# Trainium2: q and k by feature multiplied with both halves of X in one 512-column product, and a VectorE sum of the two results

## The chip, the cores and the metric

One core of one Trainium2 chip runs the whole kernel. The metric is the time on the device in microseconds (us): 742.98 us in the median of three runs (742.56 to 743.75).

## What is computed

Three layers on 256 tokens (S) of width 1024, all in float32. Layer one: two attentions of 8 heads each side by side (a forgetting attention and a banded one), an output projection, a layer norm, a convolutional feed-forward block (2816 features, doubled) and a norm. Layer two: a retention with 4 heads (keys and queries of 256 features, rotated) beside an attention over latents with 8 heads, an output projection and a norm. Layer three: a causal attention with 16 heads (q and k rotated), a gate, an output projection and a norm. Cut to what the change touches:

```python
proj = x @ w_in                                   # layer one
q_a, k_a, v_a, f_a, q_b, k_b, v_b = jnp.split(proj, SPLITS, axis=-1)
...
h = x @ w_in                                      # layer three (layer two likewise, with retnet_rotate)
q, k, v, g = _split(h, ODD_SPLITS)
q = rope(_heads(q, MOBA_HEADS), pos)
k = rope(_heads(k, MOBA_HEADS), pos)
```

## The kernel before

**Chunks and units.** The weights are cut into 232 units, mostly 128 x 1024 values. One unit is loaded by SyncE's DMA queue into one of 5 raw buffers. ScalarE rounds it to `w_hi` (L1303) and VectorE takes the remainder `w_lo` (L1514); six ring slots hold the pairs. A float32 product is made of three rounded ones: hi x hi, hi x lo, lo x hi. The activations lie transposed in `X`, for each of the 8 tiles of 128 features first the 256 high parts and then the 256 low ones, next to each other. Several units make a chunk (function `chunks`, L68), and a chunk's result lies in PSUM banks 0 to 3 until it is evacuated. Banks 4 to 7 belong to attention.

**Kinds of chunks.** In a chunk of kind F (L1001) the weight tile is stationary, and `three` (L953 to L957) issues three products of 256 columns for each of the 8 tiles. Two units share one bank of 512 columns. Kind W (L1008), so far used for the feed-forward block alone, issues for each tile one product of `w_hi` with all 512 columns of `X`, high and low (L1012), and one of `w_lo` with the 256 high columns (L1013). The sum over its two halves of columns has to be made afterwards, and each unit takes a whole bank. PE runs each unit in two halves of 4 tiles. A half of F is 12 matmuls and a half of W is 8.

**What holds a bank.** `at` (L180 to L191) gives each chunk its banks in turn, aligned to its width, and notes in `before` which chunk held each. The first matmul of a chunk waits until the holders are evacuated (`chunk_waits`, L807).

**Evacuation.** Layer one's q and k (chunks kA0, qA0, kA1, qA1, kB0, qB0 of two units, kB10, qB10, kB11, qB11 of one) are copied by ScalarE (`copy_feat`, L1343 to L1347). The q and k of retention (rk0 to rq3) and of layer three (mk00, mq00, mk01, mq01, mk10, mq10, mk11, mq11) are rotated by VectorE straight from PSUM (`rope`, L1523). With width 64 that is a shuffle, a product with the cosine, which frees the bank, a product with the sine, and a sum. With width 256 it is five smaller steps.

**Order.** The function `plan` (L260) writes one list of steps, `ORDER`, and every engine walks it and does its own part of each step, strictly in that order. Attention runs in the background: a step of it is put between the halves of the chunks. For four heads at a time these are `scores` (PE, L1077), `soft` (VectorE, L1669 and L1670), `exp` (ScalarE, L1393 and L1395), `norm` (VectorE, L1677 to L1680), `pt` (three transposes on PE, L1120, which wait for the `norm` of their head) and `pv` (PE, L1140). The head's number stands in brackets here: pt(32) is the transpose of head 32 of the list of 40 jobs. `evac(c)` stands behind the last half of chunk c. The output projections of the three layers are the chunks out1, out2 and out3. rv0 to rv3, mv0, mv1, vA and vB are values, and mg and mgt are gates.

Of the kernel before, what the change touches and what calls it, by code (L numbers as in the profile page):

```python
# [18 lines left out]
ALU = mybir.AluOpType  # L19
ACT = mybir.ActivationFunctionType  # L20
# [47 lines left out]
def chunks():  # L68
# [10 lines left out]


    def feat(name, c0, s, half):
        add(f"{name}{half}", "F", 2, "X", k8, "act", ("copy_feat", name[0], s, 2 * half, 2),
            ("w_in", None, cols(c0 + 256 * half, 256)))

    add("f", "F", 1, "X", k8, "dve", ("forget",), ("w_in", None, cols(FA, 8)), m=8)
# [7 lines left out]
    add("vB", "A", 4, "X", k8, "act", ("copy_tok", 1), ("w_in", None, cols(VB, 512)))  # L93
    for unit in (2, 3):
        for name, c0 in (("k", KB), ("q", QB)):
            add(f"{name}B1{unit - 2}", "F", 1, "X", k8, "act", ("copy_feat", name, 1, unit, 1),
                ("w_in", None, cols(c0 + P * unit, P)))
    add("out1", "B", 8, "S", k8, "dve", ("norm", 0), ("w_out", k8, None))
    add("up01", "A", 4, "X", k8, "act", ("up_tok",),
# [21 lines left out]

    def ret_qk(r):
        for name, c0 in (("k", RK), ("q", RQ)):
            add(f"r{name}{r}", "F", 2, "X", k8, "dve", ("rope", name, 1 - r // 2, 2 * (r % 2), 256),
                ("w_in_even", None, [c0 + 256 * r + c for c in even_perm]), after_job=24 * (r // 2))

    def ret_v(r):
# [28 lines left out]

    def moba_qk(half, a):
        for name, c0 in (("k", 1024), ("q", 0)):
            add(f"m{name}{half}{a}", "F", 2, "X", k8, "dve", ("rope", name, 1 - half, 2 * a, 64),
                ("w_in_odd", None, [c0 + 512 * half + 256 * a + 64 * h + i for h in range(4) for i in turn_perm]), after_ret=4)  # L160

    def moba_gate(half, a):
# [13 lines left out]
    add("out3", "B", 8, "S", k8, "dve", ("norm", 3), ("w_out_odd", k8, None), at=2)  # L176


    width = dict(F=1, W=2, A=2, B=4, Q1=4, Q2=4)
    at, held, n_act, n_dve, u = 0, [None] * 4, 0, 0, 0  # L180
    for c, ch in enumerate(out):
        w = width[ch["kind"]]
        if ch.get("in_job"):
            ch["bank"], ch["before"] = 4, {}
        else:
            at = ch.get("at", (at + w - 1) // w * w % 4)
            banks = [bank_of(at, x) for x in range(w)]
            ch["bank"], ch["before"] = at, {b: held[b] for b in banks if held[b] is not None}
            for b in banks:
                held[b] = c  # L190
            at = (at + w) % 4  # L191
        ch["u0"] = u
        u += ch["n"]
        if ch["who"] == "act":
            n_act += 1
        else:
            n_dve += 1
        ch["count"] = n_act if ch["who"] == "act" else n_dve
# [471 lines left out]
def build(nc, t):  # L670
    with ExitStack() as ctx:
# [280 lines left out]
        def _(pe):  # L952
# [19 lines left out]
            def mm(step):  # L972
# [8 lines left out]
                if kind in ("Q1", "Q2"):  # L981
                    if part == 0:
                        chunk_waits(pe, c, (2 * i, 2 * i + 1))
                elif i == 0 and kind == "B":
                    chunk_waits(pe, c, [bank_of(b0, 2 * part + x) for x in (0, 1)])
                elif i == 0 and ch.get("by_token"):
                    chunk_waits(pe, c, (b0 + part,))
                elif i == 0 and part == 0:
                    chunk_waits(pe, c, range(b0, b0 + (2 if kind in ("A", "W") else 1)))
                if u == 1 and part == 0:  # L990
                    pe.wait_ge(half_lo, 1)
                elif u == 1 or part == 0:
# [300 lines left out]
        def _(act):  # L1293
# [31 lines left out]
            def evac(c):  # L1325
# [3 lines left out]
                if ch.get("beside"):  # L1329
# [2 lines left out]
                        last = nc.scalar.activation(halves_of(c)[a:a + HD, :], acc[b:b + HD, b0, 0:S], ACT.Copy)  # L1332
                    last.then_inc(kpe_turned, 1)
                    return
                if kind in ("rope", "norm"):
                    return
                if kind in ("mla_q", "mla_kv"):
                    act.wait_ge(w_used, ch["u0"] + 1)
# [1 line left out]
                    wait_acc(act, c)  # L1340
                if kind != "conv":
                    after_waits(act, ch)
                if kind == "copy_feat":  # L1343
                    _, which, s, first, units = e
                    dst = (qT if which == "q" else kT)[s][:, first:first + units, :]
                    nc.scalar.activation(dst, acc[:, b0, 0:units * S].rearrange("p (a s) -> p a s", a=units), ACT.Copy)\
                        .then_inc(evac_act, 1)  # L1347
                elif kind == "up_tok":
                    nc.scalar.activation(rot[:, :, :], acc[:, b0:b0 + 2, :], ACT.Copy).then_inc(evac_act, 1)
                elif kind == "ret_v":  # L1350
                    nc.scalar.activation(ret_values(e[1])[0], acc[:, b0:b0 + 2, :], ACT.Copy).then_inc(rv_hi, 1)
# [144 lines left out]
        def _(dve):  # L1496
# [26 lines left out]
            def rope(c):  # L1523
# [8 lines left out]
                if ch.get("beside"):  # L1532
                    dve.wait_ge(kpe_turned, 1)
                    both = halves_of(c)
                    nc.vector.tensor_tensor(both, both, acc[:, ch["bank"], 0:S], ALU.add).then_inc(evac_dve, 1)
                    dve.wait_ge(evac_dve, ch["count"])
                    x = both.unsqueeze(1)
                if ch["evac"][0] == "mla_q":
                    dve.wait_ge(qn_copied, 1 + ch["evac"][1])
                wide = rope_width(c) == 256  # L1540
                cos = tab[:, 0, int(wide), :].unsqueeze(1).to_broadcast([P, nt, S])
                if wide:
                    sin = tab[:, 1, 1, :]
                    nc.vector.tensor_tensor(part[:, 0, :], x[:, 1, :], sin, ALU.mult)
                    nc.vector.tensor_tensor(part[:, 1, :], x[:, 0, :], sin, ALU.mult)
                else:
                    nc.vector.stream_shuffle(part, x, [i ^ 16 for i in range(32)])
                turned = nc.vector.tensor_tensor(out, x, cos, ALU.mult)
                if ch.get("beside"):
                    link(turned)  # L1550
                else:
                    turned.then_inc(evac_dve, 1)
# [20 lines left out]
            def evac(c):  # L1573
# [7 lines left out]
                    after_waits(dve, ch)  # L1581
                if kind in ("rope", "mla_q"):
                    rope(c)
                elif kind == "gate" and len(e) == 3:
                    dve.wait_ge(th_done, GATE.index(c) + 1)
                    g = gateT[:, e[1], 2 * e[2]:2 * e[2] + 2, :]
# [398 lines left out]
```

## Time and profile before

| | |
|---|---|
| median of three runs | 742.98 us |
| the profiled execution, its own time | 743.13 us |
| its span, first to last instruction | 741.3 us |
| TensorE (PE) busy | 729.9 us, 98% |
| VectorE (DVE) busy | 546.6 us, 74% |
| ScalarE (ACT) busy | 395.7 us, 53% |
| mean granted TensorE clock | 0.996 of full speed |
| chain that ended last | PE 92%, DMA 3%, DVE 2% |

PE counts as busy while any matmul is under way. Matmuls overlap, so the mean duration of one says little. What one costs is the distance from its start to the start of the next. DVE is the engine that the added sums run on; its share is a mean over stages between 60% and 98%.

### The profile page before, as it was taken

Reading aid. Unit: us, or ns where it says so; the run is one execution under the profiler, and the core shown is the slowest. Engines: PE = TensorE matmul, PEld = TensorE weight load, DVE = VectorE, ACT = ScalarE, POOL = GpSimd, SP = SyncE. Lnnn points to the kernel's source line nnn. Section 1 sums busy time; section 2 is a strip of 40 time slices with the busy share of each in tenths; the row PEclk is TensorE's granted clock in tenths of the full one; section 3 lists DMA queues with packets and bytes.
Section 4 is the critical chain, followed back from the end, with each engine's and each line's share of the span. In section 5 each row is a group of like instructions: output and inputs, shape, how many; then the busy total and the mean of one; then the engine's idle time right before and its main releaser. Section 6 shows DMA issues by size and latency. Waiting matters only on the chain.

```text
span 741.3 us, 11927 instructions
## 1 busy us (share of the span) xinstructions
PE 729.9 (98%) x4436; PEld 637.6 (86%) x4436; DVE 546.6 (74%) x953; ACT 395.7 (53%) x646; POOL 44.6 (6%) x57
## 2 busy tenths in 40 slices
PE   8999999999999999999999999999999999999995
PEld 7898877888888888789999888988888879999884
DVE  4766677799999855768776558966674587879665
ACT  5576671787777665067544544343444424555640
POOL 0000001021111200100000000000000010000002
PEclk9999999999999999999999999999999999999998
DMA  8864372567565596255445443553576616544512
GB/s 297 283 241 142 117 245 94 171 198 243 191 196 165 171 326 215 94 193 193 140 155 175 145 137 114 191 182 132 178 280 195 220 43 233 166 134 151 200 34 80
DMA packets 37193, 130.87 MB, mean 177 GB/s; under 512 B 4296, under 2 KB 4688, under 8 KB 37008
## 3 DMA queue, kind: packets, MB, share of 16 engines
q1 hardware_dynamic: 35136, 124.04, 49.6%
q0 software_dynamic: 1552, 5.51, 2.4%
q8 instruction: 36, 0.59, 0.3%
q10 hardware_dynamic: 448, 0.56, 0.2%
q14 instruction: 21, 0.17, 0.1%
HBM read 129.03 MB, written 1.06 MB: 175 GB/s over the span
## 4 chain that ended last, share of the span: by engine, by line
PE 92%; DMA 3%; DVE 2%; ACT 1%; issue 1%; DVEq 0%; SPq 0%; POOL 0%; POOLq 0%; ACTq 0%
PE acc L955 23%; PE acc L957 22%; PE acc L956 22%; PE acc L1012 10%; PE acc L1013 5%; PE acc L1120 2%; PE acc L1140 2%; PE acc L1110 1%; PE acc L1159 1%; PE acc L1077 1%; DMA raw<-in_w 1%; PE acc L1172 1%; DMA ryb<-cum 1%; DVE w_lo L1514 1%; DMA res<-in_x 1%
## 5 line engine op out<-in xcount | busy, mean ns | idle before, releaser
L1514 DVE TENSOR_TENSOR w_lo<-raw,w_hi 128x1024 fp32r<-128x1024 f32 (+1 forms) x218 | 260.0, 1212 | 69.1 <-ACT w_hi L1303 66.5
L1303 ACT ACTIVATE w_hi<-raw 128x1024 fp32r<-128x1024 f32 (+1 forms) x218 | 223.9, 1046 | 75.1 <-PE acc L957 61.3
L955 PE MATMUL acc<-X,w_hi 128*128 128x256 f32 (+1 forms) x520 | 149.8, 288 | 0.0
L957 PE MATMUL acc<-X,w_lo 128*128 128x256 f32 (+1 forms) x520 | 147.1, 283 | 0.0
L956 PE MATMUL acc<-X,w_hi 128*128 128x256 f32 (+1 forms) x520 | 147.0, 283 | 0.0
L1012 PE MATMUL acc<-X,w_hi 128*128 128x512 f32 x320 | 111.2, 392 | 0.0
L955 PE MATMUL acc<-w_hi,S_hi 128*128 128x512 f32 x256 | 101.3, 396 | 0.0
L955 PEld LDWEIGHTS acc<-X,w_hi 128*128 128x128 f32 (+1 forms) x520 | 98.8, 190 | 2.4 <-issue 1.7
L956 PE MATMUL acc<-w_lo,S_hi 128*128 128x512 f32 x256 | 99.8, 390 | 0.0
L957 PE MATMUL acc<-w_hi,S_lo 128*128 128x512 f32 x256 | 99.8, 390 | 0.0
L956 PEld LDWEIGHTS acc<-X,w_hi 128*128 128x128 f32 (+1 forms) x520 | 98.8, 190 | 0.5
L957 PEld LDWEIGHTS acc<-X,w_lo 128*128 128x128 f32 (+1 forms) x520 | 98.7, 190 | 0.2
L1013 PE MATMUL acc<-X,w_lo 128*128 128x256 f32 x320 | 89.6, 280 | 0.0
L1012 PEld LDWEIGHTS acc<-X,w_hi 128*128 128x128 f32 x320 | 59.9, 187 | 13.2
L955 PE MATMUL acc<-w_hi,X 128*128 128x512 f32 x176 | 70.6, 401 | 0.0
L957 PE MATMUL acc<-w_hi,X 128*128 128x512 f32 x176 | 68.8, 391 | 0.0
L956 PE MATMUL acc<-w_lo,X 128*128 128x512 f32 x176 | 68.7, 390 | 0.0
L1013 PEld LDWEIGHTS acc<-X,w_lo 128*128 128x128 f32 x320 | 60.5, 189 | 0.0
L955 PEld LDWEIGHTS acc<-w_hi,S_hi 128*128 128x128 f32 x256 | 48.1, 188 | 10.7 <-issue 0.8
L957 PEld LDWEIGHTS acc<-w_hi,S_lo 128*128 128x128 f32 x256 | 48.1, 188 | 10.3
L956 PEld LDWEIGHTS acc<-w_lo,S_hi 128*128 128x128 f32 x256 | 48.1, 188 | 9.3
L957 PEld LDWEIGHTS acc<-w_hi,X 128*128 128x128 f32 x176 | 33.0, 188 | 7.1
(224 smaller groups left out, 973.9 us busy)
## 6 DMA issues: line engine op xcount, KB each, us to landing
raw<-in_w SPq DMA_DIRECT2D x227, 512.0 KB, 4.2
gate<-in_ln_gain POOLq DMA_DIRECT2D x4, 512.0 KB, 4.1
gate<-in_ln_bias POOLq DMA_DIRECT2D x4, 512.0 KB, 5.3
raw<-in_w SPq DMA_DIRECT2D x4, 256.0 KB, 3.3
gate<-in_bias SPq DMA_DIRECT2D x1, 1024.0 KB, 7.8
out<-res SPq DMA_DIRECT2D x4, 256.0 KB, 2.1
res<-in_x SPq DMA_DIRECT2D x3, 256.0 KB, 5.0
rot<-cum POOLq DMA_DIRECT2D x1, 512.0 KB, 4.5
```

What stands on the lines that cost most here:

```text
L955: nc.tensor.matmul(out, a_hi, b_hi, start=start, stop=False)
L956: nc.tensor.matmul(out, a_hi, b_lo, start=False, stop=False)
L957: return nc.tensor.matmul(out, a_lo, b_hi, start=False, stop=stop)
L1012: nc.tensor.matmul(acc[:, b0 + i, :], wh[:, w], X[:, k, :, :], start=k == 0, stop=False)
L1013: last = nc.tensor.matmul(acc[:, b0 + i, 0:S], wl[:, w], X_hi[:, k, :], start=False, stop=k == KT - 1)
L1077: last = nc.tensor.matmul(logits(j)[tt], qT[s][rows, h // 2, tt * P:(tt + 1) * P], kT[s][rows, h // 2, 0:nk], start=True, stop=True)
L1110: last[i] = nc.tensor.matmul(dst, a, b, start=first, stop=final)
L1120: last = nc.tensor.transpose(job[:, pt_bank(j), b * P:(b + 1) * P], probs(j)[:, b * P:(b + 1) * P], ident)
L1140: last = nc.tensor.matmul(out_of(j, i)[i % 2 * HD:(i % 2 + 1) * HD, q0:q0 + n], vv[s][:, tt, v], ptbuf(j + i)[:, b0:b0 + n], start=tt == 0 ...
L1159: last = nc.tensor.transpose(out[:, i * P:(i + 1) * P], res[:, tt, k * P:(k + 1) * P], ident)
L1303: nc.scalar.activation(home(u, "hi")[:, 0:n], raw[:, u % RAW, 0:n], ACT.Copy).then_inc(hi_done, 1)
L1514: nc.vector.tensor_tensor(home(u, "lo")[:, 0:n], raw[:, u % RAW, 0:n], home(u, "hi")[:, 0:n].bitcast(F32), ALU.subtract).then_inc(lo_done, 1)
```

## The change

Kind F becomes kind W for all 22 chunks of q and k by feature in the three layers: 48 units. The table entries say what evacuates each of them.

```diff
     def feat(name, c0, s, half):
-        add(f"{name}{half}", "F", 2, "X", k8, "act", ("copy_feat", name[0], s, 2 * half, 2),
+        add(f"{name}{half}", "W", 2, "X", k8, "dve", ("sum_feat", name[0], s, 2 * half, 2),
...
-            add(f"{name}B1{unit - 2}", "F", 1, "X", k8, "act", ("copy_feat", name, 1, unit, 1),
+            add(f"{name}B1{unit - 2}", "W", 1, "X", k8, "dve", ("sum_feat", name, 1, unit, 1),
...
-            add(f"r{name}{r}", "F", 2, "X", k8, "dve", ("rope", name, 1 - r // 2, 2 * (r % 2), 256),
+            add(f"r{name}{r}", "W", 2, "X", k8, "dve", ("rope", name, 1 - r // 2, 2 * (r % 2), 256),
...
-            add(f"m{name}{half}{a}", "F", 2, "X", k8, "dve", ("rope", name, 1 - half, 2 * a, 64),
+            add(f"m{name}{half}{a}", "W", 2, "X", k8, "dve", ("rope", name, 1 - half, 2 * a, 64),
...
-    width = dict(F=1, W=2, A=2, B=4, Q1=4, Q2=4)
+    width = dict(F=1, A=2, B=4, Q1=4, Q2=4)
...
-        w = width[ch["kind"]]
+        w = ch["n"] if ch["kind"] == "W" else width[ch["kind"]]
...
-                if kind == "copy_feat":
-                    _, which, s, first, units = e
-                    dst = (qT if which == "q" else kT)[s][:, first:first + units, :]
-                    nc.scalar.activation(dst, acc[:, b0, 0:units * S].rearrange("p (a s) -> p a s", a=units), ACT.Copy)\
-                        .then_inc(evac_act, 1)
...
+                if ch["kind"] == "W":
+                    halves = acc[:, bank:bank + 2, :].rearrange("p a (x s) -> p a s x", x=2)
+                    nc.vector.tensor_reduce(out, halves, AX_X, ALU.add).then_inc(evac_dve, 1)
+                    dve.wait_ge(evac_dve, ch["count"])
+                    x = out
...
-                    nc.vector.stream_shuffle(part, x, [i ^ 16 for i in range(32)])
+                    read = nc.vector.stream_shuffle(part, x, [i ^ 16 for i in range(32)])
+                if ch["kind"] == "W":
+                    link(read)
                 turned = nc.vector.tensor_tensor(out, x, cos, ALU.mult)
-                if ch.get("beside"):
+                if ch.get("beside") or ch["kind"] == "W":
                     link(turned)
...
+                elif kind == "sum_feat":
+                    _, which, s, first, units = e
+                    dst = (qT if which == "q" else kT)[s][:, first:first + units, :]
+                    halves = acc[:, b0:b0 + units, :].rearrange("p a (x s) -> p a s x", x=2)
+                    nc.vector.tensor_reduce(dst, halves, AX_X, ALU.add).then_inc(evac_dve, 1)
```

PE has 384 matmuls of 256 columns less (three become two in each of 384 tiles) and 384 of the rest have 512 columns. ScalarE loses 10 copies. VectorE gains 22 sums, of 1024 values to 512 per partition (18 of them) or of 512 to 256 (4). In the rotations the sum comes first and frees the banks, and every later step works in place on the result in SBUF, with a wait between them. Each chunk of two units now holds two banks and not one, so two such chunks fill the four banks, and `before` names other chunks: kB11 and qB11 hold the first two banks that out1 takes (before, kB10 and qB10 did), rq1 holds the bank that mg10 takes (before, rk1), and kA0 holds those of vA. The list `ORDER` itself is the same.

VectorE where layer three's last q chunk, mq11, is evacuated ahead of head 32's `norm`, before:

```order
L1547 STREAM_SHUFFLE rtmp<-acc 128x512 [waits ry_done,w_used]
L1548 TENSOR_TENSOR qT<-acc,tab 128x512
L1558 TENSOR_TENSOR rtmp<-rtmp,tab 128x512 [waits evac_dve]
L1559 TENSOR_TENSOR qT<-qT,rtmp 128x512 [waits dve_chain]
L1694 SCALAR_TENSOR_TENSOR ryb<-acc,gate 128x512 [waits y_lo,evac_dve,o_ready]
L1677 RECIPROCAL small<-small 128x2 [waits exp_done]
L1679 TENSOR_SCALAR pr<-pr,small 128x128 [waits dve_chain]
L1680 TENSOR_SCALAR pr<-pr,small 128x256
```

and now:

```order
L1535 TENSOR_REDUCE qT<-acc 128x512 [waits ry_done,w_used]
L1547 STREAM_SHUFFLE rtmp<-qT 128x512 [waits evac_dve]
L1550 TENSOR_TENSOR qT<-qT,tab 128x512 [waits dve_chain]
L1560 TENSOR_TENSOR rtmp<-rtmp,tab 128x512 [waits dve_chain]
L1561 TENSOR_TENSOR qT<-qT,rtmp 128x512 [waits dve_chain]
L1701 SCALAR_TENSOR_TENSOR ryb<-acc,gate 128x512 [waits y_lo,evac_dve,o_ready]
L1684 RECIPROCAL small<-small 128x2 [waits exp_done]
L1686 TENSOR_SCALAR pr<-pr,small 128x128 [waits dve_chain]
L1687 TENSOR_SCALAR pr<-pr,small 128x256
```

One instruction and one wait are added ahead of the `norm`; nothing changes its place.

VectorE in layer one, between the last step of `soft(3)` and `norm(0)`, before:

```order
L1670 ISA pr,small<-acc,rot 128x256
L1670 ISA small 128x1
L1514 TENSOR_TENSOR w_lo<-raw,w_hi 128x1024 [waits w_used,hi_done]
L1669 ISA peT,small<-acc,tab 128x128 [waits sc_ready]
L1669 ISA small 128x1
L1670 ISA peT,small<-acc,rot 128x256
L1670 ISA small 128x1
L1677 RECIPROCAL small<-small 128x2 [waits exp_done]
```

and now:

```order
L1509 TENSOR_TENSOR w_lo<-raw,w_hi 128x1024 [waits w_used,hi_done]
L1676 ISA peT,small<-acc,tab 128x128 [waits sc_ready]
L1676 ISA small 128x1
L1677 ISA peT,small<-acc,rot 128x256
L1677 ISA small 128x1
L1590 TENSOR_REDUCE kT<-acc 128x512 [waits w_used]
L1684 RECIPROCAL small<-small 128x2 [waits exp_done]
```

The sum of kA1 has come between them; before, ScalarE copied that chunk.

VectorE at the end of layer one's q and k, with the sums of kB11 and qB11, now:

```order
L1709 TENSOR_TENSOR S_lo<-acc,S_hi 128x512 [waits y_hi]
L1590 TENSOR_REDUCE kT<-acc 128x256 [waits w_used]
L1684 RECIPROCAL small<-small 128x2 [waits exp_done]
L1686 TENSOR_SCALAR pr<-pr,small 128x128 [waits dve_chain]
L1687 TENSOR_SCALAR pr<-pr,small 128x256
L1509 TENSOR_TENSOR w_lo<-raw,w_hi 128x1024 [waits w_used,hi_done]
L1590 TENSOR_REDUCE qT<-acc 128x256 [waits w_used]
L1676 ISA peT,small<-acc,gate 128x128 [waits pt_ready,sc_ready]
```

Before, the same stretch had neither of the two sums:

```order
L1702 TENSOR_TENSOR S_lo<-acc,S_hi 128x512 [waits y_hi]
L1677 RECIPROCAL small<-small 128x2 [waits exp_done]
L1679 TENSOR_SCALAR pr<-pr,small 128x128 [waits dve_chain]
L1680 TENSOR_SCALAR pr<-pr,small 128x256
L1514 TENSOR_TENSOR w_lo<-raw,w_hi 128x1024 [waits w_used,hi_done]
L1669 ISA peT,small<-acc,gate 128x128 [waits pt_ready,sc_ready]
```

The second of them, qB11's, is the one that the first matmul of out1 waits for.

## Rows read from the trace of the kernel before

**Rows 1.** The page: busy us of each engine (share of the span) xinstructions.

```profile
PE 729.9 (98%) x4436; PEld 637.6 (86%) x4436; DVE 546.6 (74%) x953; ACT 395.7 (53%) x646; POOL 44.6 (6%) x57
```

**Rows 2.** Windows: us, busy us (count) of PE, PEld, DVE, ACT, POOL, clock, DMA.

```profile
464.00:482.00 18.00, 18.00 (x151) 17.87 (x150) 17.28 (x28) 7.35 (x8) 0.00 (x0) 1.00 0.59 199
...
660.00:681.00 21.00, 21.00 (x184) 20.03 (x183) 20.41 (x50) 10.59 (x24) 0.00 (x0) 1.00 0.39 136
```

**Rows 3.** Timeline of PE: start us, us, operation; kind F, 60 matmuls apart.

```profile
14.88 0.28 PE L955 MATMUL acc<-X,w_hi 128*128 128x256 f32 x1
...
22.09 0.28 PE L955 MATMUL acc<-X,w_hi 128*128 128x256 f32 x1
```

**Rows 4.** Timeline of PE in the feed-forward block: kind W, 57 pairs apart.

```profile
159.94 0.39 PE L1012 MATMUL acc<-X,w_hi 128*128 128x512 f32 x1
...
179.70 0.39 PE L1012 MATMUL acc<-X,w_hi 128*128 128x512 f32 x1
```

**Rows 5.** Instructions by line and shape, on VectorE: count, busy us, mean ns, idle.

```profile
L1742 DVE BATCH_NORM_STATS2 small<-res 128x6 f32<-128x512 f32 x16 | 11.1, 695 | 0.5
L1548 DVE TENSOR_TENSOR kT<-acc,tab 128x512 f32<-128x512 f32 x8 | 5.4, 679 | 0.0
L1596 DVE TENSOR_TENSOR S_lo<-acc,S_hi 128x1024 fp32r<-128x1024 f32 x4 | 4.9, 1223 | 5.4 <-ACT S_hi L1351 5.4
```

**Rows 6.** Timeline of VectorE around mk10: the steps of one rotation.

```profile
659.77 0.74 DVE L1547 STREAM_SHUFFLE rtmp<-acc 128x512 f32<-128x512 f32 x1
660.40 0.67 DVE L1548 TENSOR_TENSOR kT<-acc,tab 128x512 f32<-128x512 f32 x1
661.11 0.69 DVE L1558 TENSOR_TENSOR rtmp<-rtmp,tab 128x512 f32<-128x512 f32 x1
```

**Rows 7.** Timeline of VectorE in layer one: norm(0), a split, the end of norm(1).

```profile
43.46 0.16 DVE L1677 RECIPROCAL small<-small 128x2 f32<-128x2 f32 x1
...
43.86 0.35 DVE L1680 TENSOR_SCALAR pr<-pr,small 128x256 f32<-128x256 f32 x1
44.96 1.23 DVE L1514 TENSOR_TENSOR w_lo<-raw,w_hi 128x1024 fp32r<-128x1024 f32 x1 [0.75 <-ACT w_hi L1303]
...
46.49 0.35 DVE L1680 TENSOR_SCALAR pr<-pr,small 128x256 f32<-128x256 f32 x1
```

**Rows 8.** Timeline of PE: pt(0) and pt(1).

```profile
44.77 0.49 PE L1120 MATMUL acc<-cst,pr 128*128 128x128 f32 x3
...
46.90 0.55 PE L1120 MATMUL acc<-cst,pr 128*128 128x128 f32 x3 [0.21 <-DVE pr L1680]
```

**Rows 9.** Timeline after qB11: a split on VectorE, out1's first matmul.

```profile
94.17 1.23 DVE L1514 TENSOR_TENSOR w_lo<-raw,w_hi 128x1024 fp32r<-128x1024 f32 x1
...
94.81 0.40 PE L955 MATMUL acc<-w_hi,S_hi 128*128 128x512 f32 x1
```

**Rows 10.** Timeline at rq1's end: its last matmul, mg10's first, VectorE's first step on rq1.

```profile
386.55 0.28 PE L957 MATMUL acc<-X,w_lo 128*128 128x256 f32 x1
386.67 0.28 PE L955 MATMUL acc<-X,w_hi 128*128 128x256 f32 x1
...
386.87 0.43 DVE L1544 TENSOR_TENSOR rtmp<-acc,tab 128x256 f32<-128x256 f32 x1 [1.34 <-PE acc L957]
```

**Rows 11.** Timeline in retention: VectorE's first step on rk3; rv2's first matmul.

```profile
476.47 0.42 DVE L1544 TENSOR_TENSOR rtmp<-acc,tab 128x256 f32<-128x256 f32 x1
...
481.30 0.40 PE L955 MATMUL acc<-w_hi,X 128*128 128x512 f32 x1
```

**Rows 12.** Timeline of layer three: mk10's and mq11's rotation, norm(32)'s end, pt(32).

```profile
659.77 0.01 DVE L1547 LOAD_MASK_SELECT rtmp<-acc  x1 [1.34 <-PE acc L957]
...
681.49 0.01 DVE L1547 LOAD_MASK_SELECT rtmp<-acc  x1 [0.72 <-PE acc L957]
...
685.16 0.35 DVE L1680 TENSOR_SCALAR pr<-pr,small 128x256 f32<-128x256 f32 x1
...
686.75 0.49 PE L1120 MATMUL acc<-cst,pr 128*128 128x128 f32 x3
```

More of the change, by code:

```diff
@@ L988, in mm @@
                 elif i == 0 and part == 0:
-                    chunk_waits(pe, c, range(b0, b0 + (2 if kind in ("A", "W") else 1)))
+                    chunk_waits(pe, c, range(b0, b0 + (2 if kind == "A" else ch["n"] if kind == "W" else 1)))
                 if u == 1 and part == 0:
@@ L1334, in evac @@
                     return
-                if kind in ("rope", "norm"):
+                if kind in ("rope", "norm", "sum_feat"):
                     return
@@ L1342, in evac @@
                     after_waits(act, ch)
-                if kind == "copy_feat":
-                    _, which, s, first, units = e
-                    dst = (qT if which == "q" else kT)[s][:, first:first + units, :]
-                    nc.scalar.activation(dst, acc[:, b0, 0:units * S].rearrange("p (a s) -> p a s", a=units), ACT.Copy)\
-                        .then_inc(evac_act, 1)
-                elif kind == "up_tok":
+                if kind == "up_tok":
                     nc.scalar.activation(rot[:, :, :], acc[:, b0:b0 + 2, :], ACT.Copy).then_inc(evac_act, 1)
@@ L1544, in rope @@
                     nc.vector.tensor_tensor(part[:, 0, :], x[:, 1, :], sin, ALU.mult)
-                    nc.vector.tensor_tensor(part[:, 1, :], x[:, 0, :], sin, ALU.mult)
+                    read = nc.vector.tensor_tensor(part[:, 1, :], x[:, 0, :], sin, ALU.mult)
                 else:
-                    nc.vector.stream_shuffle(part, x, [i ^ 16 for i in range(32)])
+                    read = nc.vector.stream_shuffle(part, x, [i ^ 16 for i in range(32)])
+                if ch["kind"] == "W":
+                    link(read)
                 turned = nc.vector.tensor_tensor(out, x, cos, ALU.mult)
-                if ch.get("beside"):
+                if ch.get("beside") or ch["kind"] == "W":
                     link(turned)
```

## The prediction

> **What bounds the kernel now.** I read the page first: PE is busy for 98% of the span, VectorE for 74% [rows 1]. So a PE that issues faster should shorten the kernel one for one. The shares hide two things, though, so I went to the windows next: where q and k of layer three and the later part of retention's are made, VectorE has nothing to spare, 20.41 us of 21 and 17.28 of 18 [rows 2]. The change adds work to just that engine there. Then came the timelines, for the distances between matmuls and for each place where PE takes something that VectorE has made. The reader is to see there how early it is ready.
>
> **What PE gains.** A mean matmul duration is no price, since matmuls overlap. In kind F 60 matmuls take 22.09 - 14.88 = 7.21 us, so three of them, one weight tile, take 0.360 us [rows 3]. In kind W 57 pairs take 179.70 - 159.94 = 19.76 us, 0.347 us for a tile [rows 4]. The columns are the same (768), and only one start of a matmul in three is saved: 0.0138 us a tile, 0.055 us a half. With 48 units of 8 tiles that makes 384 x 0.0138 = **5.3 us less**, if nothing waits. I take it whole.
> The Trainium skill ("TensorE: Matmul & The Clock Gate", section Back-to-back issue gap) gives the distance as N/2.4 + 2.5 ns, by which a tile saves one times 2.5 ns and the kernel, as an estimate, 1.0 us in place of 5.3. The rows show distances some 10 ns longer for each matmul than that formula, and the sum goes by the rows.
>
> **What the sum on VectorE costs.** No reduction of this shape is in the trace. Two bounds: 0.68 us, if the 512 values written set it, as in a product from PSUM with 512 results; and 2.3 us, if reading with a jump of 256 values halves the rate: 1.22 us as for 1024 values from PSUM, and once more what 1024 values take, 2 x (1.223 - 0.679) = 1.09 us [rows 5]. The nearest row is the statistics operation, which reads 512 values, writes 6 and takes 0.695 us [rows 5]: what is read sets the time. So I take the 1.22 us of 1024 values read, and 0.68 us for the four sums of 512.
> In a rotation there is a wait more, too. Of steps without a wait the second starts 0.63 us after one of 0.74 begins (overlap 0.11); after a wait it starts 0.71 us after one of 0.67 (0.04 later than its end) [rows 6]. So the added wait costs about 0.14 us, and the sum ahead of it 1.25: **1.39 us for each rotation**. In layer one no wait follows, and the next step overlaps: 1.14 us. What ScalarE is relieved of (10 copies) I cost at nothing; it is 53% busy [rows 1].
>
> **Where that reaches PE.** I follow how far PE stands ahead (-) of its old schedule or behind (+).
>
> *Layer one, pt(1).* PE took pt(1) at 46.90, directly after norm(1) ended at 46.49 + 0.35 = 46.84 [rows 7, 8]. So this chain set the time already. The sum of kA1 now stands ahead of norm(0), which ended at 44.21: it ends at 45.35. The split behind it, which had waited 0.75 us until 44.96, starts 0.39 us later, and so norm(1) ends at 47.23. PE's lead of 14 halves (0.8 us) is gone, and it stands at **+0.4** instead. (vA's wait for kA0's sum, just before, is swallowed by this one.)
>
> *Layer one, out1.* The 17 halves that follow bring -0.9, to -0.5. Then out1's first matmul, at 94.81 before [rows 9], waits for qB11's sum. On VectorE that stands behind the sum of kB11 (0.62) and a split that ended at 95.40 [rows 9]: 95.40 + 0.62 + 0.68 = 96.70, less the 0.5 by which all of this comes earlier, is 96.2. PE goes on at **+1.4**. Behind the waiting matmul stand scores(14) and all of out1.
>
> *Layer two, mg10.* 16 halves of rk0 to rq1 bring -0.9. But mg10, which is F still and has no PE step between it and rq1, now takes a bank of rq1. Before, it started 0.12 us after rq1's last matmul, at 386.67; VectorE could begin on rq1 at 386.87 after 1.34 us of idling [rows 10], so it isn't late. 386.87 + 1.22 + 0.05 = 388.14 is a stall of 1.47 us. Stage: **+0.6**.
>
> *Layer two, rk2 to rq3.* -0.9 again. VectorE is full here [rows 2] and falls behind by 1.39 us for each rotation. The tightest place is rv2, which takes rk3's banks: their sum ends at 476.47 + 2 x 1.39 + 1.22 = 480.47, and PE arrives at 481.30 - 0.88 = 480.42 [rows 11]. Within 0.1 us nothing is lost: **-0.8**.
>
> *Layer three.* 20 halves from mk00 to mk10 bring -1.1. At mk10 VectorE had idled for 1.34 us, so it starts there on time [rows 12]. From there to mq11 it has no idle time but 0.72 us, and gets three rotations' extra, 3 x 1.39 = 4.17. It begins on mq11 at 681.49 - 0.72 + 4.17 = 684.94, needs 1.39 more there, and from the old start to the end of norm(32) 685.51 - 681.49 = 4.02 [rows 12]: norm(32) ends at 690.35. PE took pt(32) at 686.75 with 1.24 us to spare [rows 12]; now it stands there 3.6 us later than before, against the schedule at mk10. The 12 halves between are lost in that wait. Stage: **+2.5**. The splits, which PE also needs, run several units ahead and are not what PE meets first.
>
> **Sum.** 1.4 + 0.6 - 0.8 + 2.5 = +3.7 us. On the profiled execution's 743.13 us that gives 746.8. It lies 0.15 above the median of the runs, so against that: **746.7 us, 0.5% slower**. Put otherwise: 5.3 us are gained and 9.0 lost in waits.
>
> **The rivals.**
> *Faster.* VectorE's delay doesn't reach PE through the long chains, pt(1) and pt(32), which rest on delays added up over several chunks. Only two waits then remain, at mg10 (1.5) and, for qB11's sum alone, 0.3 + 0.68, 1.0 at out1. 743.0 - 5.3 + 2.5 = **740.2 us**. For it speaks that PE is busy throughout and that VectorE has 26% over the whole; against it, that no idle time stands in that stretch [rows 2, 12]. It decides if norm(32) ends less than 2 us late.
> *Same.* The sum costs 0.68 us and not 1.22. Each sum takes 0.54 us less: pt(1) comes at +0.0, out1 at about +0.4, the mg10 stage is +0.05, retention -0.9, layer three 2.5 - 4 x 0.54 = +0.35. That makes **742.9 us**. The statistics row speaks against it [rows 5].
> *Much slower.* The jumping read halves the rate, 1.09 us more for each sum of 1024 values and half of that for 512. On top of my sum, layer one takes 1.1 more at pt(1) and 2 x 0.55 at out1, and mg10 takes 1.1. Retention misses its 0.1 us of play by up to 3 such sums less what is spare, about 3.0; layer three takes 4 x 1.09 at pt(32), since the chain from mk10 is unbroken. 3.7 + 2.2 + 1.1 + 3.0 + 4.4 = 14.4: **757 us**. No operation in the trace reads PSUM with such a jump, so nothing speaks against it but that all of VectorE's rates so far go by count. The Trainium skill ("SBUF — State Buffer", section Door 1: The DMA port swizzle) has it that PSUM is read in lines of two float32 values and that scattered access slows matmuls; whether VectorE's reads too, no run here shows.
>
> **How the numbers follow.** Chances: my sum 0.60, faster 0.17 (in it 0.03 for nearly the full gain, 738), same 0.12, much slower 0.11. The likeliest time is 746.7; its own range, 744.5 to 750.0, takes in sums from 1.1 to 1.5 us and a stall more or less. The range for 8 in 10 reaches down to the faster rival and up part of the way to the much slower one: 740.0 to 752.5. What this kernel's measurement tells from no change is 0.2%, 1.5 us. Under 741.5: 0.18; between: 0.13; over 744.5: 0.69.
>
> **What would show it.** In the changed kernel's profile: PE's instructions fewer by 384; distances of 0.347 us a tile; 18 sums of 1.22 us and 4 of 0.68; PE idle before mg10 for 1.5 us and before out1 for nearly 2, both released by the sum's line; before pt(32) for 3 to 4 us, released by the `norm`'s product (the line that was L1680). It would be wrong if the wait before pt(32) is under 1 us or isn't there, if the sums take over 1.5 us or under 0.9, or if the split line releases PE, which I cost at nothing.

## The result, and the profile after

| | before | after |
|---|---|---|
| median | 742.77 us | 753.27 us (752.15 to 755.69) |
| profiled execution, its own time | 743.13 us | 752.32 us |

The column before has four executions; the 742.98 us at the top of this document is the median of three of them. The ratio is 1.0142, with a 95% interval of 1.0125 to 1.0158: **slower by 1.4%**. The forecast was 746.7 us, 0.5% slower, with a range up to 752.5. The direction was right. The loss is nearly three times as large, and the result lies 0.8 us outside the range.

The page of the changed kernel, the same line as in [rows 1], and the windows of [rows 2]:

```profile
PE 728.8 (97%) x4052; PEld 615.8 (82%) x4052; DVE 575.2 (77%) x979; ACT 391.2 (52%) x636; POOL 44.5 (6%) x57
```

```profile
464.00:482.00 18.00, 18.00 (x107) 15.60 (x106) 17.76 (x24) 7.34 (x8) 0.00 (x0) 1.00 0.36 121
660.00:681.00 21.00, 20.60 (x136) 17.18 (x135) 19.84 (x39) 8.28 (x16) 0.00 (x0) 1.00 0.42 138
```

PE has its 384 instructions less. VectorE has 28.6 us and 26 instructions more. That is one sum for each chunk, and the chunks are 26, not 22 as written above: 10 in layer one, 8 in retention, 8 in layer three. So 22 sums have 1024 values to read and 4 have 512, where the prediction counts 18 and 4. The 48 units are right, and no time in its sum rests on the number of chunks. In retention it now fills 17.76 us of 18, as the prediction feared, and no wait comes of it there.

What a sum costs, from the groups by line and shape (count, busy us, mean ns, idle before it):

```profile
L1535 DVE TENSOR_REDUCE kT<-acc 128x512 f32<-128x1024 f32 x8 | 9.8, 1219 | 1.9 <-PE acc L1013 1.9
L1535 DVE TENSOR_REDUCE qT<-acc 128x512 f32<-128x1024 f32 x8 | 9.7, 1217 | 0.0
...
L1590 DVE TENSOR_REDUCE kT<-acc 128x512 f32<-128x1024 f32 x3 | 3.6, 1217 | 0.1
...
L1590 DVE TENSOR_REDUCE kT<-acc 128x256 f32<-128x512 f32 x2 | 1.4, 686 | 0.2 <-PE acc L1013 0.2
```

The groups left out have three more large ones and two more small ones (qT in layer one). 1.22 and 0.69 us: both were predicted to within 0.01 us, so the rivals "same" (0.68 for the large one) and "much slower" (2.3) are out at once.

PE's waits of the changed kernel, by engine and line (us in total, times, longest):

```profile
PE acc L1120 <- DVE pr L1687: 3.9, 2, 3.2
PE acc L955 <- DVE gate L1594: 2.3, 1, 2.3
PE acc L955 <- DVE qT L1535: 1.7, 1, 1.7
PE acc L955 <- DVE qT L1590: 1.6, 1, 1.6
...
PE acc L955 <- DVE kT L1590: 0.5, 1, 0.5
PE acc L1077 <- DVE qT L1561: 0.4, 1, 0.4
```

L1120's 3.9 us are 3.2 at pt(32) and 0.76 at pt(0). That makes four large waits. Three were forecast: pt(32) (L1120, 3.2 us), mg10 (the sum in a rotation, L1535) and out1 (the sum of layer one, L1590). **The fourth, 2.3 us on a gate's line, is nowhere in the prediction.** These are the places in order of time.

Layer one, early: vA's first matmul and pt(0).

```profile
22.60 0.50 PE L955 MATMUL acc<-w_hi,X 128*128 128x512 f32 x1 [0.54 <-DVE kT L1590]
44.70 0.55 PE L1120 MATMUL acc<-cst,pr 128*128 128x128 f32 x3 [0.76 <-DVE pr L1687]
```

vA waits for kA0's sum, and the sum of kA1 ahead of norm(0) makes PE wait at pt(0), one place before the pt(1) of the prediction. At pt(1) itself PE now has no wait. Counted from f, PE is 0.45 us behind its old schedule after the first of these, 1.20 at pt(0) and 0.86 at pt(1); the prediction had 0.4 at pt(1).

Layer one, around out1. Timeline of PE, then of VectorE:

```profile
93.80 0.28 PE L1013 MATMUL acc<-X,w_lo 128*128 128x256 f32 x1
95.64 0.50 PE L955 MATMUL acc<-w_hi,S_hi 128*128 128x512 f32 x1 [1.56 <-DVE qT L1590]
```

```profile
93.77 1.22 DVE L1509 TENSOR_TENSOR w_lo<-raw,w_hi 128x1024 fp32r<-128x1024 f32 x1
94.90 0.68 DVE L1590 TENSOR_REDUCE qT<-acc 128x256 f32<-128x512 f32 x1
```

As forecast: qB11's sum stands behind a split [rows 9], and out1's first matmul waits for it.

Layer two, rq1 and mg10, against [rows 10]:

```profile
385.29 0.40 PE L1012 MATMUL acc<-X,w_hi 128*128 128x512 f32 x1
...
386.70 0.40 PE L1012 MATMUL acc<-X,w_hi 128*128 128x512 f32 x1
386.94 0.28 PE L1013 MATMUL acc<-X,w_lo 128*128 128x256 f32 x1
388.91 0.39 PE L955 MATMUL acc<-X,w_hi 128*128 128x256 f32 x1 [1.69 <-DVE qT L1535]
```

```profile
385.37 2.35 DVE L1509 TENSOR_TENSOR w_lo<-raw,w_hi 128x1024 fp32r<-128x1024 f32 x2
387.64 1.22 DVE L1535 TENSOR_REDUCE qT<-acc 128x512 f32<-128x1024 f32 x1
```

Before, VectorE had idled 1.34 us when rq1 came [rows 10]. Now it is still at two splits, and the sum starts some 0.4 us after it could.

The first two PE rows of that fence are four weight tiles apart: (386.70 - 385.29) / 4 = 0.353 us a tile, 1.41 us a half. The prediction had 0.347 [rows 4].

Layer three, from mq11 to pt(32), against [rows 12]:

```profile
688.07 0.39 PE L957 MATMUL acc<-w_hi,X 128*128 128x512 f32 x1
691.64 0.55 PE L1120 MATMUL acc<-cst,pr 128*128 128x128 f32 x3 [3.19 <-DVE pr L1687]
```

```profile
686.15 1.22 DVE L1535 TENSOR_REDUCE qT<-acc 128x512 f32<-128x1024 f32 x1
687.42 0.01 DVE L1547 LOAD_MASK_SELECT rtmp<-qT  x1
687.42 0.73 DVE L1547 STREAM_SHUFFLE rtmp<-qT 128x512 f32<-128x512 f32 x1
688.19 0.69 DVE L1550 TENSOR_TENSOR qT<-qT,tab 128x512 f32<-128x512 f32 x1
...
691.24 0.35 DVE L1687 TENSOR_SCALAR pr<-pr,small 128x256 f32<-128x256 f32 x1
```

From the sum's start to the shuffle's 1.27 us, and from there to the next step 0.77 where it was 0.63 [rows 6]: 1.41 us more for a rotation, 1.39 predicted. PE starts mk10 1.42 us later than before and pt(32) 4.89 later: the wait takes 3.47 us of schedule, 3.6 predicted.

And out3, at which the prediction did not look:

```profile
713.18 0.29 PE L957 MATMUL acc<-X,w_lo 128*128 128x256 f32 x1
713.30 0.49 PE L1120 MATMUL acc<-cst,pr 128*128 128x128 f32 x3
716.13 0.50 PE L955 MATMUL acc<-w_hi,S_hi 128*128 128x512 f32 x1 [2.34 <-DVE gate L1594]
```

```profile
713.61 1.22 DVE L1509 TENSOR_TENSOR w_lo<-raw,w_hi 128x1024 fp32r<-128x1024 f32 x1
...
714.93 0.29 DVE L1686 TENSOR_SCALAR peT<-peT,small 128x128 f32<-128x128 f32 x1
715.13 0.35 DVE L1687 TENSOR_SCALAR peT<-peT,small 128x256 f32<-128x256 f32 x1
715.40 0.68 DVE L1594 SCALAR_TENSOR_TENSOR gate<-gate,acc 128x512 f32<-128x512 f32 x1
```

mgt11's last matmul starts at 713.18. Its gate comes on VectorE only at 715.40, behind the norms of jobs 36 to 39 and their splits. The plan sets out3 to begin at bank 2. Before, banks 2 and 3 had been held by mv1, which ScalarE had copied long ago. With two-bank chunks the allocation has moved on by two: banks 2 and 3 now belong to mgt10 and mgt11, the two chunks just before. The windows behind that wait (the column after POOL's is the granted clock):

```profile
714.00:716.00 2.00, 0.00 (x0) 0.00 (x0) 1.96 (x5) 0.81 (x2) 0.00 (x0) 1.00 0.21 84
...
717.00:719.00 2.00, 2.00 (x9) 1.57 (x8) 0.00 (x0) 0.26 (x1) 0.00 (x0) 0.58 0.00 0
719.00:721.00 2.00, 2.00 (x7) 1.52 (x6) 0.00 (x0) 0.23 (x1) 0.00 (x0) 0.56 0.00 0
721.00:723.00 2.00, 2.00 (x14) 1.69 (x13) 0.08 (x1) 1.44 (x2) 0.00 (x0) 1.00 0.00 0
```

From 717 to 721 us PE gets little more than half of its clock, mostly the 1.2 GHz level. Nothing like it is in the kernel before, apart from the last microseconds, when PE has finished. From out3's first matmul to pt(38) PE loses another 1.6 us.

The profiled executions by stage (how much later each place starts in the changed kernel):

| place | later by | this stage | predicted |
|---|---|---|---|
| f, the first chunk | -1.27 | | |
| up to rv0 (layer one, out1) | +0.88 | +2.15 | +1.4 |
| mg10 | +2.24 | +1.36 | +0.6 |
| mv0 (rk2 to rq3 in it) | +2.04 | -0.20 | -0.8 |
| pt(32) | +4.89 | +2.85 | +2.5 |
| out3 | +7.62 | +2.73 | 0 |
| pt(38), behind the low clock | +9.21 | +1.59 | 0 |

Of out3's 2.73 us, 0.15 arise between pt(32) and pt(36), and 2.58 in the wait itself.

The -1.27 is no gain of the change. In the other profiled runs below, f starts 0.5 to 1.4 us earlier than in the profile of before, those without a change near it too. Counted from f to the end, the changed kernel's profiled execution takes 10.5 us longer; the two executions as a whole differ by 9.2.

### The profile page after: what moved, and what is told of

Read it like the earlier page. It is cut to its first block, busy times and chain, and to the rows that moved or that the text cites. A ratio compares the mean times of both kernels' runs of the same rounds, so it can differ in the third digit from the quotient of the medians.

```text
span 750.5 us, 11174 instructions
## 1 busy us (share of the span) xinstructions
PE 728.8 (97%) x4052; PEld 615.8 (82%) x4052; DVE 575.2 (77%) x979; ACT 391.2 (52%) x636; POOL 44.5 (6%) x57
## 4 chain that ended last, share of the span: by engine, by line
PE 83%; DVE 10%; DMA 3%; issue 2%; ACT 1%; DVEq 0%; SPq 0%; POOL 0%; ACTq 0%; POOLq 0%
PE acc L955 17%; PE acc L957 17%; PE acc L956 17%; PE acc L1012 16%; PE acc L1013 8%; DVE w_lo L1509 3%; PE acc L1120 1%; PE acc L1140 1%; PE acc L1110 1%; PE acc L1077 1%; PE acc L1159 1%; DMA raw<-in_w 1%; PE acc L1172 1%; DMA res<-in_x 1%; DMA ryb<-cum 1%
## 5 line engine op out<-in xcount | busy, mean ns | idle before, releaser
L1012 PE MATMUL acc<-X,w_hi 128*128 128x512 f32 x704 | 249.7, 397 | 0.0
L1013 PE MATMUL acc<-X,w_lo 128*128 128x256 f32 x704 | 197.1, 280 | 0.0
L1012 PEld LDWEIGHTS acc<-X,w_hi 128*128 128x128 f32 x704 | 132.0, 187 | 30.6 <-issue 1.3
L1013 PEld LDWEIGHTS acc<-X,w_lo 128*128 128x128 f32 x704 | 133.0, 189 | 0.3
L955 PE MATMUL acc<-X,w_hi 128*128 128x256 f32 (+1 forms) x136 | 39.1, 287 | 1.7 <-DVE qT L1535 1.7
L955 PEld LDWEIGHTS acc<-w_hi,X 128*128 128x128 f32 x176 | 33.1, 188 | 7.3 <-DVE kT L1590 0.8
L957 PEld LDWEIGHTS acc<-w_hi,X 128*128 128x128 f32 x176 | 33.0, 188 | 7.1
L957 PE MATMUL acc<-X,w_lo 128*128 128x256 f32 (+1 forms) x136 | 38.5, 283 | 0.0
L956 PE MATMUL acc<-X,w_hi 128*128 128x256 f32 (+1 forms) x136 | 38.4, 282 | 0.0
L956 PEld LDWEIGHTS acc<-w_lo,X 128*128 128x128 f32 x176 | 33.1, 188 | 6.2
L1323 ACT ACTIVATE X<-acc 128x512 fp32r<-128x512 f32 x16 | 9.4, 597 | 53.5 <-PE acc L1159 53.3
```

Source lines behind the costliest of these rows:

```text
L955: nc.tensor.matmul(out, a_hi, b_hi, start=start, stop=False)
L956: nc.tensor.matmul(out, a_hi, b_lo, start=False, stop=False)
L957: return nc.tensor.matmul(out, a_lo, b_hi, start=False, stop=stop)
L1012: nc.tensor.matmul(acc[:, b0 + i, :], wh[:, w], X[:, k, :, :], start=k == 0, stop=False)
L1013: last = nc.tensor.matmul(acc[:, b0 + i, 0:S], wl[:, w], X_hi[:, k, :], start=False, stop=k == KT - 1)
L1323: nc.scalar.activation(hi, src, ACT.Copy).then_inc(t_hi, 1)
```

## The experiments

All edits are against the changed kernel. In most of them a table turns named chunks back to F (with ScalarE's copy in layer one), and another sets the first bank of a chunk:

```diff
     def add(name, kind, n_units, src, tiles, who, evac, pick, **kw):
+        if name in AT:
+            kw["at"] = AT[name]
+        if name in NARROW:
+            kind = "F"
+            if evac[0] == "sum_feat":
+                who, evac = "act", ("copy_feat",) + evac[1:]
```

### Is out3's wait a matter of the bank?

```diff
+    AT = {'out3': 0}
+    NARROW = []
```

> The whole change, but out3 begins at bank 0, so that its first matmuls take the banks of mv1 (copied by ScalarE, long free) and not those of mgt10 and mgt11, the chunk just before it. Theory (the bank's holder): PE waits before out3 only because mgt11's gate stands on VectorE behind norms and splits; the wait of 2.5 us goes, and with it the stretch at a granted clock of 0.5 behind it, 1.6 to 1.8 us. Time 753.3 - 4.2 = 749 us, 0.8% over before; clock 1.0 all through out3; pt(32)'s wait of 3.6 us stays as it is. Rival (VectorE is late by so much that out3 or the tail waits anyway, for the norms that make its input or for bank 2 two pieces later): within 1 us of the changed kernel, 752.5 to 753.5. Second rival (the low clock has nothing to do with the wait): 750.8, with the 0.5 still there near 717 us.

750.24 us (748.29 to 752.15), 3.0 us less than the changed kernel; ratio to before 1.0103 (1.0084 to 1.0121). The gate's line is gone from PE's waits, and out3 follows mgt11 without a gap. The bank was the cause. But it is 1.2 us less than I expected, and the low clock was not gone either: it has moved to pt(32), whose wait of 3.3 us had been followed by full clock in the changed kernel's profile. Windows of this kernel:

```profile
688.00:692.00 4.00, 1.75 (x8) 1.13 (x6) 3.85 (x7) 1.26 (x5) 0.00 (x0) 1.00 0.37 131
692.00:694.00 2.00, 0.97 (x4) 0.97 (x5) 1.96 (x5) 1.58 (x3) 0.00 (x0) 0.62 0.03 8
694.00:695.00 1.00, 1.00 (x3) 0.72 (x3) 0.97 (x5) 1.00 (x2) 0.00 (x0) 0.50 0.00 0
```

The five executions order themselves by their mean granted clock: 748.29 us at 0.997, 749.42 and 750.24 at 0.995, 750.83 at 0.994, 752.15 at 0.993. Of the changed kernel's four the slowest has the lowest too: 752.15, 752.32 and 754.21 at 0.994, 755.69 at 0.991. After a long wait the clock falls in some executions and not in others.

### One layer at a time

NARROW holds the chunks of the two other layers.

> Only layer one's q and k (10 chunks) take the two halves in one product and are summed; retention's and layer three's stay as before. From the shifts in the trace of the changed kernel, counted from its own start, layer one loses 2.1 us up to out1 and nothing comes after: 742.8 + 2.1 = 744.9 us, with PE idle before out1 for about 1.8 us and before pt(0) for about 1. My prediction's stage had +1.4: 744.2. Rival (a shift in an early stage is taken up later, where PE waits for something that doesn't depend on it): no difference from before, 742.8.

> Only retention's q and k (8 chunks) take the change. From the trace's shifts: +1.3 us at mg10 (stall 1.9, 16 halves that gain 0.03 each), nothing lost behind it: 742.8 + 1.2 = 744.0 us. My prediction's two stages had +0.6 and -0.8: 742.6. Rival (VectorE, full between 464 and 482 us, is late for rv2 or for out2): 745 or more, with a new wait of PE on the split line or the rotation's line after 470 us.

> Only layer three's q and k (8 chunks) take the change. From the trace's shifts: pt(32) +3.3, out3 +2.6, the low clock behind it +1.6, gains -0.4: 742.8 + 7.1 = 749.9 us. My prediction's stage had +2.5: 745.3. If the three layers add up, e2 + e3 + e4 less twice before is 753.3, as the changed kernel. Rival (the stages depend on each other: layer three's wait is set by VectorE's lag from retention and is smaller when that starts on time): under 748.5, and the three don't add up to 753.3 but to less than 752.

| only in | us | ratio to before (95%) | against before |
|---|---|---|---|
| layer one | 744.14 | 1.0024 (1.0015 to 1.0033) | +1.66 |
| layer two | 743.76 | 1.0017 (1.0008 to 1.0026) | +1.28 |
| layer three | 750.78 | 1.0112 (1.0096 to 1.0127) | +8.30 |

Together +11.2 us, against +10.5 (9.3 to 11.7 by the interval) for the whole change. Within that noise, of one to two us, the stages add up, and a loss in an early one is not recovered later. Layer one lost somewhat less than expected, layer three somewhat more. Layer three alone is four fifths of the loss. In its profile pt(32) waits 3.2 us, out3 2.3 us, and a clock of 0.50 stands at 716 us. The rival that a late start from retention makes pt(32)'s wait is out: the same wait comes with retention unchanged.

### PE's side alone, and the banks alone

The first kernel here leaves the sums out: q and k hold only the product with X's high half.

```diff
+    AT = {'mg10': 1, 'out1': 2, 'out3': 0}
...
-                    halves = acc[:, bank:bank + 2, :].rearrange("p a (x s) -> p a s x", x=2)
-                    nc.vector.tensor_reduce(out, halves, AX_X, ALU.add).then_inc(evac_dve, 1)
-                    dve.wait_ge(evac_dve, ch["count"])
-                    x = out
+                    x = acc[:, bank:bank + 2, 0:S]
```

with ScalarE's copy of `acc[:, b0:b0 + units, 0:S]` in place of `sum_feat`, and without the wait inside the rotation that the sum needs. The second is the whole change with the same three banks.

> The 26 chunks take both halves in one product as in the change, but the sums are left out: the rotations and ScalarE's copies (back in layer one) read only the high half's 256 columns of each bank, so X's low half is missing from q and k. mg10, out1 and out3 begin at banks that were read long before. This is the PE side of the change alone. By the distances in the traces so far (1.413 against 1.440 us for a half in most chunks, 0.030 on the mean of 90) 96 halves bring 2.9 us: 742.5 - 2.9 = 739.6, at most 740.3 with small waits. By my prediction's price of 0.055 a half: 737.2. Rival (PE's lead is lost to other waits even without the sums, as for weights or for splits): 741.5 or more.

> The whole change with its sums, and only the first banks of three chunks moved: out1 begins at banks 2, 3 (kB10, qB10), mg10 takes bank 1 (rk1), out3 begins at bank 0 (mv1). Theory (where a wait is set by who holds the bank, a bank freed earlier removes it): from e1's 750.2, less 1.85 at mg10 and 1.7 at out1: 746.7 us. What stays is pt(0), pt(32) with its 3.3 us, and what low clock follows that. Rival (VectorE's delay sits in front of other readers and comes out a few steps later, at mlaq1, at the first steps of up, or in out1's norm): 748.5 or more.

Without sums: 740.00 us, ratio 0.9973 (0.9964 to 0.9982), 2.3 us faster than before and close to the 2.9 expected. That is what this schedule gains at most from the change, 0.024 us a half by the medians. From f to the end the trace has 2.6 us, 0.027 a half. With the sums and the same banks: 745.95 us, ratio 1.0053 (1.0041 to 1.0065), 0.7 better than expected. The difference of 6.0 us is the price of the sums on VectorE, with the banks the same. Most of it stands at one place: in the profiled executions 5.2 of 6.3 us arise between pt(31) and pt(38). PE's timeline in the kernel with sums, at pt(32), and the windows behind it:

```profile
683.91 0.39 PE L966 MATMUL acc<-w_hi,X 128*128 128x512 f32 x1
687.58 0.90 PE L1129 MATMUL acc<-cst,pr 128*128 128x128 f32 x3 [3.28 <-DVE pr L1701]
688.13 0.78 PE L964 MATMUL acc<-w_hi,X 128*128 128x512 f32 x1
```

```profile
686.00:688.00 2.00, 0.42 (x2) 0.42 (x3) 1.96 (x6) 1.04 (x2) 0.00 (x0) 0.79 0.00 0
688.00:690.00 2.00, 2.00 (x8) 1.62 (x7) 1.96 (x6) 1.96 (x3) 0.00 (x0) 0.50 0.21 47
```

The waits before out1, mg10 and out3 are gone. Counted from f, this kernel stands 1.2 us earlier than before just ahead of pt(32), 2.3 later at it and 3.7 later behind the low clock, with nothing lost from there to the end. So three of the four large waits came from who held a bank.

### Is it the idling that lowers the clock?

The kernel of the last section, with PE kept busy while it waits for norm(32):

```diff
                 j = step[1]
+                if j == 32:
+                    bank_free(pe, step)
+                    for _ in range(28):
+                        nc.tensor.transpose(job[:, pt_bank(j), 0:P], ident, ident)
                 pe.wait_ge(p_done, j + 1)
-                bank_free(pe, step)
+                if j != 32:
+                    bank_free(pe, step)
```

> The kernel of e6_banks with 28 more transposes (of a constant, 0.105 us each by the distance of pt's own, so 2.9 us) that PE issues ahead of its wait for norm(32), into the bank that pt(32) then writes. They make no result; pt(32) starts no earlier. Theory (the granted clock falls because PE idles 3.3 us there): the clock stays at 1.0 from 684 to 692 us and the 1.1 to 1.4 us behind it are not lost: 746.0 - 1.3 = 744.7 us, pt(33) 1.75 us after pt(32) as in the kernel before. Rival (the clock falls for another reason, such as the load as a whole): 746.0, with 0.5 near 688 us again. Third possibility (the filling delays pt(32) itself): later by what the 28 take over 3.3 us.

> The kernel of e6_banks once more, beside e9_fill on the same chip: 746.0 us, with a wait of 3.3 us before pt(32) and a stretch at a granted clock of 0.5 behind it in most executions. If e9_fill is faster than this run by 1 us or more, the clock's part is shown on one chip.

744.58 us with the filling and 746.40 without, on one chip: **1.8 us**, for work that makes no result. Ratios to before: 1.0036 (1.0023 to 1.0049) and 1.0053 (1.0041 to 1.0065). PE with the filling, and its windows:

```profile
684.59 3.22 PE L1129 MATMUL acc<-cst 128*128 128x128 f32 x28
687.97 0.55 PE L1134 MATMUL acc<-cst,pr 128*128 128x128 f32 x3 [0.16 <-DVE pr L1706]
```

```profile
686.00:688.00 2.00, 1.84 (x18) 1.60 (x16) 1.96 (x6) 0.65 (x2) 0.00 (x0) 1.00 0.00 0
688.00:690.00 2.00, 2.00 (x11) 1.53 (x12) 1.97 (x5) 2.00 (x3) 0.00 (x0) 1.00 0.00 0
```

VectorE does the same in both, and pt(32) still starts on norm(32)'s end; only the clock stays at 1.00. This is not one execution's luck: the mean granted clock is 0.996 to 0.998 in all six executions with the filling and 0.994 to 0.996 in all ten without (0.995 in the five on this chip). Idling on PE's side is the cause here. By the profiles the clock's part is 1.3 to 1.5 us (pt(34) comes 4.86 and 5.08 us after pt(32) in the two profiled executions without the filling, and 3.57 with it); by the medians of the two kernels it is 1.8.

### How much slack the chain to pt(32) has

First only mk00 to mq01 in kind W, then kind W wherever VectorE seemed to have time, then two rotations more.

```diff
+    AT = {'out3': 0}
+    NARROW = [every chunk but mk00, mq00, mk01, mq01]
```

```diff
+    AT = {'out1': 2, 'mg10': 1, 'out3': 0}
+    NARROW = ['kA0', 'kA1', 'mk10', 'mk11', 'mq10', 'mq11', 'qA0', 'qA1']
```

```diff
+    AT = {'out1': 2, 'mg10': 1}
+    NARROW = ['kA0', 'kA1', 'mk11', 'mq11', 'qA0', 'qA1']
```

> Only mk00, mq00, mk01, mq01 take the change (out3 begins at bank 0); mk10 to mq11 are F. Theory (pt(32) is late through the unbroken chain on VectorE from mk10 to norm(32), and what stood before mk10 is swallowed by the 1.3 us that VectorE idles there): pt(32) has no wait over 0.3 us and the time is 742.5 - 16 x 0.03 = 742.0 us, against 750.8 for all eight chunks. Rival (VectorE carries the delay of the first four past mk10): pt(32) waits 1 to 2.5 us, 743 to 745.

> The banks of e6, and kind W with sums only where VectorE has time: kB, qB of layer one, all of retention, mk00 to mq01 (64 halves). kA, qA and mk10 to mq11 are F as before. Theory: 64 x 0.030 = 1.9 us gained and no wait longer than before: 742.5 - 1.9 = 740.6 us, faster than both kernels. Rival (each sum, wherever it stands, costs PE something within a few us): 742 to 744.

> The kernel of e7_mixed with mk10 and mq10 in kind W as well (mk11 and mq11 stay F). In e7's trace norm(32) ends 1.25 us before PE takes pt(32), and VectorE idles 0.73 us before mq11's rotation: 1.98 us of slack. Theory (each rotation adds 1.39 us to an unbroken chain, slack is spent first): 2 x 1.39 - 1.98 = 0.8 us of wait, and 0.24 more since PE is that much earlier; the gain of 8 halves is lost in it. 741.5 + 0.8 = 742.3 us, wait before pt(32) 1.0 us, no low clock. Rival (the wait comes with the last rotation's own latency, mq11's, not with the added-up delay): no wait, 741.3.

| kind W in | us | ratio to before (95%) |
|---|---|---|
| mk00 to mq01 | 741.34 | 0.9990 (0.9981 to 0.9998) |
| kB, qB, retention, mk00 to mq01 | 741.48 | 0.9992 (0.9984 to 1.0001) |
| the same, mk10 and mq10 too | 741.32 | 0.9991 (0.9982 to 0.9999) |

(The last kernel leaves out3's bank as the plan has it: with mk11 and mq11 in kind F, its first banks are mv1's again.) Four chunks of layer three cost nothing at pt(32), where all eight made PE wait 3.2 us: what counts for that wait begins at mk10, as the prediction had it. The last kernel is the test of its slack. The expected wait of 1.0 us is 0.7 us from PE's last start to pt(32)'s, against 0.23 before, 0.33 of it shown as idle:

```profile
684.03 0.39 PE L966 MATMUL acc<-w_hi,X 128*128 128x512 f32 x1
684.75 0.55 PE L1129 MATMUL acc<-cst,pr 128*128 128x128 f32 x3 [0.33 <-DVE pr L1701]
```

```profile
684.35 0.35 DVE L1701 TENSOR_SCALAR pr<-pr,small 128x256 f32<-128x256 f32 x1
```

norm(32) ends at 684.70, directly before pt(32). So two rotations just use the slack up, and the rival of the last rotation's own latency falls, by this one profile: mq11 is F here and PE waits all the same. PE's timeline has 0.48 us lost at pt(32), and 0.35 more at a head's scores before it, where PE waits 0.25 us for mq10's rotation. With 0.24 gained in mk10 and mq10 and 0.14 lost behind pt(32), this kernel falls back by about the expected 0.8 us against the middle one from mk10 on. The medians, 741.48 and 741.32, don't show it.

The middle kernel missed its number. The trace has 2.0 us gained from f to the end, as expected, but the medians only 0.8, and its interval takes in no change. Before's profiled run (743.13) lies above the median of its runs and this kernel's (740.78) below. So of the 1.9 us expected for 64 halves the runs bear out less than one. The first and the last kernel of the table are the fastest complete ones of this study, 0.1% under the kernel before and 1.5% under the changed one by the ratios; by the bound of 0.2% the former is no difference.

## Why the prediction was wrong, point by point

- **What bounds the kernel; the wait at each place where PE takes something of VectorE's.** Right, and sufficient for three of the four large waits.
- **The sum costs 1.22 us (0.68 for the small one), a rotation 1.39 in all.** Right: 1.22, 0.69 and 1.41. The statistics row [rows 5] was the right guide: what is read sets the time. A read with a jump of 256 values costs VectorE nothing. The Trainium skill ("SBUF — State Buffer", section Door 1: The DMA port swizzle) says of matmuls that scattered access to PSUM slows them. VectorE's reads here show nothing of the kind, 1.22 us for 1024 values with the jump as without.
- **PE gains 0.0138 us a tile, 5.3 us.** Mis-sized. In most chunks a half takes 1.41 us and not the 1.387 of [rows 4]. Against 1.44 in kind F this is 0.03 a half, 2.9 us; the kernel without sums gained 2.3. The stretch of [rows 4] was one of the quickest, and I took it for all. The formula of the Trainium skill ("TensorE: Matmul & The Clock Gate", section Back-to-back issue gap), given there for an isolated matmul, led to an estimate of 1.0 us. That was too low, the rows' 5.3 too high. The sum counted 69 halves as gained (the rest are swallowed at pt(1) and pt(32)), so this is 69 x 0.025 = 1.7 us of the miss, and most of the difference in retention (-0.2 for -0.8).
- **Layer one +1.4.** 2.15 measured. At out1 the place and the cause were right. Before it, the wait came at pt(0) and not at pt(1), and vA's wait of 0.54 us for kA0's sum was not "swallowed by this one": PE stood 0.46 us later at pt(1) than forecast, about as much as after vA. That the one comes of the other is read from the trace and not tested. The rest of the difference, 0.3, goes with the smaller gain of the 17 halves behind pt(1). With mg10, out1 and out3 on other banks the waits go, which shows "who holds the bank" as the mechanism.
- **mg10, a stall of 1.47.** The gap grew by 1.85 us; the stage is +1.36 for +0.6, and the smaller gain has the other half of that. "VectorE had idled for 1.34 us, so it isn't late" was the error: three rotations before it had used that up. At mk10 the same sentence did no harm, because I counted the chain from there.
- **pt(32), 3.6 late.** 3.47 measured. Right, and with it the largest wait.
- **"Layer three. Stage: +2.5", which ended at pt(32); the sum ended there too.** This is the step that failed. The prediction asked of out1 and of mg10 which chunk held their bank, and never asked it of out3, whose first bank is written in the plan beside a changed allocation. The stage behind pt(32) up to out3, nearly all of it the wait behind mgt11's gate, is 2.7 us. What follows it at half the clock is 1.6 more in the profiled run. Together 4.3 us, and the experiment that moved out3's bank gave 3.0 of it back; in its profile the low clock had come behind pt(32) instead.
- **What the clock costs.** No term of the sum had it; it was put at nothing without a reason. It was 1.6 us in the profiled execution and 1.8 us at pt(32) by the two kernels with and without filling. A wait of 3 us was priced at 3 us, and cost up to 5.
- **The rivals.** "Faster" needed norm(32) less than 2 us late; it was 3.5. None had out3 or the clock.

Counted up: forecast +3.7; 1.7 more by the smaller gain, 0.5 in layer one before pt(1), 0.4 at mg10, 0.1 less at pt(32), and 4.3 by out3 and the clock, are 10.5. The profiled execution has 10.5 counted from f, and so have the medians; that these two agree so closely is chance, as the runs of the changed kernel spread over 3.5 us.

It stays open why kind W runs at 1.387 us a half in some chunks and at 1.41 in others with the same instructions, and why the clock falls after pt(32)'s wait in one execution and not in another. A sum made in a cheaper way (a copy on ScalarE and an addition of 512 values on VectorE) was not tried.

## What to carry to other kernels

When a change alters how many buffers a step takes, print who held each buffer before and after for every later step, the ones with a fixed start above all. A consumer that now takes the buffer of the chunk just ahead of it waits for the whole queue of that chunk's reader. Price a gain from several stretches of the trace, the slowest among them. And work added to a second engine is free only as far as each chain's own slack goes: here 2 us before pt(32), so two rotations of 1.4 us were nearly free there and four cost 3.5 us, before the clock.

## What the runs showed of the hardware that was not expected

- After PE had idled 2.3 us (before out3) or 3.3 us (before pt(32)), its granted clock fell to 0.50 (the 1.2 GHz level) for about 3 us and cost 1.3 to 1.8 us. After waits of 1.6 and 1.7 us (out1, mg10) no profile shows it. After 3.2 us the changed kernel's own profile doesn't either, so it is not certain in one execution. The wait before out3 was seen only in kernels that had waited at pt(32) some 20 us before; what it does alone is not shown. Transposes without use in the wait kept the clock at 1.00 and made the kernel 1.8 us faster.
- A reduction over pairs from PSUM, each value 256 away from its partner, takes 1.22 us for 1024 values and 0.69 for 512, as long as VectorE's elementwise operations over as many values from PSUM (1.22 and 0.68).
- The same instructions of 768 columns a tile were issued every 0.347 us in one stretch and every 0.353 in another.
